# Halo values as dense products, a third output buffer, memory steps moved, and the second scan behind the second low half

**Profiler page.** How to read it: one execution, slowest core, us unless ns; L and a number is a source line. 1 busy time by engine, 2 the same in 40 slices (tenths; PEclk the granted TensorE clock), 3 DMA queues, 4 the chain that set the end, 5 groups by cost and what they waited for, 6 DMA issues and landing times.

```text
span 485.6 us, 7244 instructions; the slowest of 8 cores (481.1 to 485.6 us)
## 1 busy us (share of the span) xinstructions
PE 462.8 (95%) x2846; PEld 404.1 (83%) x2846; DVE 210.9 (43%) x393; ACT 217.0 (45%) x391; POOL 181.9 (37%) x114
## 2 busy tenths in 40 slices
PE   1999999999999997989989999999999999998997
PEld 1888787887787886968988899999999998787776
DVE  2892544453546555343552334444334221524322
ACT  4861564543245644636421547444444742335500
POOL 0021031332115036344921257988888730011300
PEclk9999999999999999868999999999999999999999
DMA  7960562232031123101622655555555699960001
GB/s 176 283 205 0 145 185 105 88 94 80 15 116 45 43 85 97 44 1 43 219 97 77 217 164 181 178 174 177 192 193 176 196 284 334 342 229 38 2 1 44
DMA packets 21882, 65.13 MB, mean 134 GB/s; under 512 B 3164, under 2 KB 6876, under 8 KB 21848
## 3 DMA queue, kind: packets, MB, share of 16 engines
q1 hardware_dynamic: 21848, 64.67, 41.8%
HBM read 62.04 MB, written 0.52 MB: 129 GB/s over the span
## 4 chain that ended last, share of the span: by engine, by line
PE 85%; DVE 5%; POOL 4%; ACT 3%; issue 2%; DMA 1%; SPq 0%; DVEq 0%; POOLq 0%; ACTq 0%
PE ps L1662 13%; PE ps L1663 13%; PE ps L1664 13%; PE ps L2023 9%; PE ps L2118 8%; PE ps L1882 6%; PE ps L1860 3%; PE ps L1690 3%; PE ps L1720 3%; PE ps L1706 2%; PE ps L1767 2%; POOL weights_a L476 1%; PE ps L2103 1%; PE ps L2187 1%; DMA weights_in_a<-in_w 1%
## 5 line engine op out<-in xcount | busy, mean ns | idle before, releaser
L476 POOL TENSOR_TENSOR weights_a<-weights_in_a,weights_a 128x1024 fp32r<-128x1024 f32 x44 | 104.7, 2395 | 123.6 <-ACT weights_a L624 123.4
L1663 PE MATMUL ps<-xl,weights_a 128*128 128x258 f32 (+3 forms) x376 | 112.3, 299 | 0.0
L1663 PEld LDWEIGHTS ps<-xl,weights_a 128*128 128x128 f32 x376 | 71.9, 191 | 1.5
L1662 PE MATMUL ps<-xh,weights_a 128*128 128x258 f32 (+3 forms) x200 | 64.9, 325 | 5.5 <-ACT xw L735 2.5
L1664 PE MATMUL ps<-xh,weights_a 128*128 128x258 f32 (+3 forms) x200 | 62.6, 313 | 0.0
L624 ACT ACTIVATE weights_a<-weights_in_a 128x1024 fp32r<-128x1024 f32 x44 | 46.1, 1055 | 29.0 <-DMA weights_in_a<-in_w 29.0
L1662 PE MATMUL ps<-xl,weights_a 128*128 128x258 f32 (+1 forms) x176 | 50.0, 284 | 0.0
L1664 PE MATMUL ps<-xl,weights_a 128*128 128x258 f32 (+1 forms) x176 | 49.5, 281 | 0.0
L1662 PEld LDWEIGHTS ps<-xh,weights_a 128*128 128x128 f32 x200 | 38.2, 191 | 12.5 <-issue 11.0
L1112 DVE TENSOR_TENSOR split_a<-ps,split_a 128x512 fp32r<-128x512 f32 (+1 forms) x32 | 20.9, 653 | 55.8 <-ACT split_a L643 55.6
L2023 PE MATMUL ps<-weights_a,xh 128*128 128x512 f32 x128 | 34.8, 403 | 10.3 <-ACT weights_a L749 10.3
(11 more groups left out here) (270 smaller groups left out, 948.0 us busy)
## 6 DMA issues: line engine op xcount, KB each, us to landing
weights_in_a<-in_w SPq DMA_DIRECT2D x70, 512.0 KB, 3.9
weights_in_b<-in_w SPq DMA_DIRECT2D x20, 512.0 KB, 3.8
xin<-in_x SPq DMA_DIRECT2D x8, 512.0 KB, 9.0
weights_in_c<-in_w SPq DMA_DIRECT2D x8, 512.0 KB, 8.9
weights_in_a<-in_w SPq DMA_DIRECT2D x16, 128.0 KB, 7.1
vback<-vtok SPq DMA_DIRECT2D x4, 448.0 KB, 3.4
xs<-in_x SPq DMA_DIRECT2D x1, 1032.0 KB, 8.9
weights_in_e<-in_w SPq DMA_DIRECT2D x2, 512.0 KB, 13.8
```

Source lines behind the costliest of these rows:

```text
L476: pool.tensor_tensor(wlo[s][:, :, :], wraw[s][:, :, :], whf[s][:, :, :], ALU.subtract).then_inc(sig(f"w_lo{s}"), 1)
L1662: pe.matmul(dst, whi[s][:, k, :], a, start=(n == 0), stop=False)
L1663: pe.matmul(dst, whi[s][:, k, :], z, start=False, stop=False)
```

**Old kernel.**

| what | before |
|---|---|
| time, median of 3 runs | 490.22 us (488.77 to 538.86) |
| profiled execution | 487.41 us, its slowest core's span 485.6 us |
| TensorE busy | 462.8 us, 95% |
| VectorE, ScalarE, GpSimd busy | 210.9, 217.0, 181.9 us |
| chain that ended last | TensorE 85%, VectorE 5%, GpSimd 4%, ScalarE 3% |

**Computes.**

```python
z = q @ k.T * 64 ** -0.5                       # per head, block of 128 queries
log_a = log_sigmoid(z) + cum[..., -1:] - cum   # cum: cumsum of log_sigmoid(-z) where key < query
y = where(mask, exp(log_a), 0) @ v             # then y * silu(gate)
p = softmax(rmsnorm(q_m) @ rmsnorm(k_m).T * 64 ** -0.5)
y_m = p @ v_m                                  # then y_m * silu(gate)
```

**Patch.** The halo values change sides: the split weights of all 16 halo columns are now loaded and the values of four heads stream against them, 512 columns at a time, into two banks (`ha`, `hb`). Every head then stands in all rows, so `h_sel` picks each head's own in a product of its own (`hy`). Attention outputs rotate through three buffers where there were two. The exponentials, maxima, scalings and reads of the memory attention are put at other steps, and the scan of head 1 for the next unit now stands behind the low half of head 1's weights.

```diff
@@ -106,8 +106,8 @@
          "k30", "qs0", "qs1", "mtok", "k31", "q3", "h1a", "h1b", "mvturn", "sg0", "sg1", "sg2", "ht0", "ht1", "S0a", "S0b",
-         "pv0", "ha", "S1a", "S1b", "S2a", "S2b", "pv1", "T0", "T1", "mg0", "T2", "mg1", "T3", "A0", "A1", "sg3", "T4", "T5",
-         "A2", "pg0", "pg1", "A3", "A4", "A5", "pm0", "pm1"]
+         "pv0", "ha", "hb", "S1a", "S1b", "pv1", "hy", "T0", "S2a", "S2b", "T1", "mg0", "T2", "mg1", "T3", "A0", "A1", "sg3",
+         "T4", "T5", "A2", "pg0", "pg1", "A3", "A4", "A5", "pm0", "pm1"]
@@ -234,10 +234,12 @@
         ysb = [at(f"ysb{n}", 182.5 + 1.03125 * n, [W], F32) for n in range(2)]
+        ysb.append(at("ysb2", 181.25, [W], F32))
...
         h_split = at("h_split", 185.75, [6, 2, 16], F32R)
-        h_y, h_mix, h_low = (at("h_y", 186.5, [PAIRS, 2], F32), at("h_mix", 186.53125, [PAIRS, 2], F32),
-                             at("h_low", 186.5625, [PAIRS, 2, 2], F32))
+        h_y, h_sel = at("h_y", 186.5, [PAIRS, 2], F32), at("h_sel", 186.5625, [16], F32)
+        h_low, h_all = at("h_low", 147, [2 * PAIRS, 64], F32), at("h_all", 149, [2 * PAIRS, 64], F32)
@@ -442,7 +444,7 @@
-            ready(sy, "ha")
+            ready(sy, "hb")
@@ -499,7 +501,7 @@
             def attention_gate(p):
...
                 gated(2 + p)
-                pool.tensor_tensor(ybuf[:, 2 + p, CONV_HALO:], ybuf[:, 2 + p, CONV_HALO:], ysb[p % 2][:, CONV_HALO:],
+                pool.tensor_tensor(ybuf[:, 2 + p, CONV_HALO:], ybuf[:, 2 + p, CONV_HALO:], ysb[p % 3][:, CONV_HALO:],
@@ -598,10 +600,10 @@
                 if u == 13:
+                    memory_scale(2)
+                    weight_lo(B_PG[0])
+                    gate(3)
                     pooling(1)
-                    weight_lo(B_PG[0])
-                    memory_scale(2)
-                    gate(3)
@@ -670,10 +672,11 @@
             def halo_low():
-                ready(sc, "ha")
-                src = bank("ha", slice(0, 32), rows_of(1)).rearrange("d (n s t) -> d n s t", s=2, t=2)[:, :, 0]
-                sc.activation(h_low[0:64, :, :, :].rearrange("d p h t -> d (p h) t"), src, ACT.Copy)\
-                    .then_inc(sig("halo_low"), 1)
+                for n, use in enumerate(("ha", "hb")):
+                    ready(sc, use)
+                    sc.activation(h_low[0:32, 4 * n:4 * n + 4, :],
+                                  bank(use, slice(0, HALF), slice(0, 32)).rearrange("r (n s d) -> r n s d", s=2, d=64)[:, :, 1],
+                                  ACT.Copy).then_inc(sig("halo_low"), 1)
@@ -862,20 +865,18 @@
                 if (u, at) == (11, 0):
                     halo_hi()
-                if (u, at) == (11, 1):
...
                 if (u, at) == (11, 2):
+                    halo_low()
...
                 if (u, at) == (12, 0):
-                    halo_low()
-                if (u, at) == (12, 1):
                     memory_exp(1)
-                    memory_exp(2)
                 if (u, at) == (12, 2):
...
                 if (u, at) == (13, 0):
+                    memory_exp(2)
@@ -1089,10 +1090,10 @@
             def halves(a):
...
-            def products(u):
+            def products(u, heads=(0, 1)):
                 c0 = first_col(u)
-                for h in range(2):
+                for h in heads:
@@ -1118,10 +1119,10 @@
                 ve.wait_ge(sig("y_low"), n + 1)
-                wait(ve, "y_mixed", p - 1)
+                wait(ve, "y_mixed", p - 2)
...
                 for h in range(2):
-                    ins = ve.tensor_tensor(ysb[p % 2][rows_of(h), cols], y[:, h, 0], ylow[0:64, h, :], ALU.add)
+                    ins = ve.tensor_tensor(ysb[p % 3][rows_of(h), cols], y[:, h, 0], ylow[0:64, h, :], ALU.add)
@@ -1168,16 +1169,21 @@
             def halo_sum():
-                ve.wait_ge(sig("halo_low"), 1)
-                y = bank("ha", slice(0, 32), rows_of(0)).rearrange("d (p h s t) -> d p h s t", p=PAIRS, h=2, s=2)
-                low = h_low[0:64, :, :, :]
-                link(ve.tensor_tensor(low.rearrange("d p h t -> d (p h) t"),
-                                      bank("ha", slice(0, 32), rows_of(0)).rearrange("d (n s t) -> d n s t", s=2, t=2)[:, :, 1],
-                                      low.rearrange("d p h t -> d (p h) t"), ALU.add))
+                for n, use in enumerate(("ha", "hb")):
+                    ve.wait_ge(sig("halo_low"), n + 1)
+                    freed(ve.tensor_tensor(h_all[0:32, 4 * n:4 * n + 4, :],
+                                           bank(use, slice(0, HALF), slice(0, 32))
+                                           .rearrange("r (n s d) -> r n s d", s=2, d=64)[:, :, 0],
+                                           h_low[0:32, 4 * n:4 * n + 4, :], ALU.add), use)
+            def halo_out():
+                ready(ve, "hy")
                 for h in range(2):
-                    ins = ve.tensor_tensor(h_y[rows_of(h), :, :], y[:, :, h, 0], low[:, :, h, :], ALU.add)
-                freed(ins, "ha")
-                is_in("ha")
+                    own = rows_of(h)
+                    ins = ve.tensor_copy(h_y[own, :, :],
+                                         bank("hy", slice(0, 16), own).rearrange("d (p h t) -> d p h t", h=2, t=2)[:, :, h])
+                freed(ins, "hy")
+                is_in("hy")
@@ -1306,6 +1312,7 @@
             ve.tensor_copy(behind[:, 0, :], ones)
+            ve.tensor_tensor(h_sel[0:32, :], ident[0:32, 0:16], ident[0:32, 16:32], ALU.add)
@@ -1389,27 +1396,30 @@
                 if (u, at) == (11, 2):
...
                     memory_den(0)
-                if (u, at) == (12, 0):
+                if (u, at) == (11, 3):
...
                 if (u, at) == (12, 1):
+                    memory_den(1)
+                if (u, at) == (12, 2):
+                    pool_read(1)
+                if (u, at) == (12, 3):
+                    halo_out()
                     memory_max(2)
-                if (u, at) == (12, 3):
-                    pool_read(1)
-                    memory_den(1)
                 if (u, at) == (13, 0):
+                    memory_probs(1)
+                if (u, at) == (13, 1):
                     memory_den(2)
-                    memory_probs(1)
                 if (u, at) == (13, 2):
...
                 if (u, at) == (14, 0):
...
                     memory_probs(3)
-                if (u, at) == (14, 1):
...
                     memory_out(1)
+                if (u, at) == (14, 2):
+                    gate_read("sg3", 5)
                 if (u, at) == (14, 3):
-                    gate_read("sg3", 5)
@@ -1428,9 +1438,11 @@
                 if u + 1 < UNITS:
-                    products(u + 1)
+                    products(u + 1, (0,))
...
                 weights_low(u, 1)
+                if u + 1 < UNITS:
+                    products(u + 1, (1,))
@@ -1754,20 +1766,29 @@
-            def halo_values(first, last):
-                if first == 0:
+            def halo_values(n):
+                use = ("ha", "hb")[n]
+                if n == 0:
...
                     emptied(pe, "ht1")
-                    open_bank("ha")
-                for n in range(first, last):
-                    p, h = divmod(n, 2)
-                    e = 8 * (p // 2) + 4 * (p % 2) + 2 * h
-                    for j in range(BLOCKS):
-                        a = h_split[:, j, :, e:e + 2] if j < 6 else behind[:, :, 0:2]
-                        ins = pe.matmul(bank("ha", slice(4 * n, 4 * n + 4)), vst[:, n, j, :], a,
-                                        start=(n + j == 0), stop=(j == BLOCKS - 1), skip_group_check=True)
-                if last == 8:
-                    filled(ins, "ha")
+                open_bank(use)
+                for j in range(BLOCKS):
+                    a = (h_split[:, j, :, :] if j < 6 else behind[:, :, :]).rearrange("p s e -> p (s e)")
+                    a = a if j < 6 else a[:, P - 16:P + 16]
+                    ins = pe.matmul(bank(use, slice(0, HALF), slice(0, 32)), a, vst[:, 4 * n:4 * n + 4, j, :],
+                                    start=(j == 0), stop=(j == BLOCKS - 1))
+                filled(ins, use)
+            def halo_own():
+                emptied(pe, "ha")
+                emptied(pe, "hb")
+                open_bank("hy")
+                for p in range(PAIRS):
+                    ins = pe.matmul(bank("hy", slice(4 * p, 4 * p + 4)),
+                                    h_all[0:32, 2 * p:2 * p + 2, :].rearrange("r h d -> r (h d)"),
+                                    h_sel[0:32, 4 * p:4 * p + 4], start=(p == 0), stop=True, skip_group_check=True)
+                filled(ins, "hy")
@@ -1972,28 +1993,28 @@
                 if here == (11, 1):
                     own(B_PV[0], "pv0", 6, 8, U0)
-                    halo_values(0, 2)
+                    halo_values(0)
                 if here == (11, 2):
-                    halo_values(2, 5)
+                    halo_values(1)
                 if here == (11, 3):
-                    halo_values(5, 8)
```

(15 more changed lines are left out.)

**Outcome.** Faster: a run takes 2.7% less time than it did.

The changed kernel takes 477.74 us (median of 4 runs, 476.93 to 477.97), beside 488.77 to 494.17 us for the kernel before, and its ratio to the kernel before is 0.9726, with a 95% interval of 0.9656 to 0.9796. A second comparison of the same kernel, with more runs, gave 478.5 us against 487.8, ratio 0.9808 [0.9783, 0.9833]. Some executions of every kernel run some per cent longer at a lower clock, as the 538.86 us of the table before does; all times from here on leave them out. So the saving is some 9 us by the closer of the two, up to 13 by the first.

The account below looks back on a forecast made before the run. TensorE was taken to bound the kernel where the change acts. Savings of 13.7 us and a sooner gate read (1.4 us wait), against 2.5 us of costs, gave about 12.7 us less: 477.5 us, between 472 and 484.

Parts of the forecast that it names:

- the narrow products: The 64 four-column halo products, loading 128x128 each, were taken to make TensorE's clock fall to half.
- The products' own time: Halo products on TensorE: 10.08 us busy becomes 16 products of 0.27 us, 4.4 us, saving 5.7 us.
- The clock behind them: TensorE work behind the halo products: 11 us takes about half at full clock, 5.5 us less.
- with the clock kept at full: Condition on TensorE's 11 us of work behind the halo products, for the 5.5 us saving.
- a second step of products: Second step of small products, a cost within the 2.5 us allowed in all.
- one table load of ScalarE more: One extra ScalarE table load, a cost within the 2.5 us allowed in all.
- new waits: ScalarE, VectorE and GpSimd chain must fit in less time; a cost within the 2.5 us allowed in all.
- strongest way to lose: TensorE waits for the exponentials and scan chain in each unit, clock falls all through; no gain, about 493 us.
- 2.5 us for the exponentials: TensorE's 2.5 us wait for eight exponentials before one projection goes, as they are split and moved apart.
- 1.4 us for the gate read: The gate read that TensorE waited 1.4 us for comes sooner.
- The second scan: Second scan behind the low half has slack in every unit and costs nothing.
- the cost term: Allowance of 2.5 us for a second step of small products, one more ScalarE table load and new waits.

**Why the prediction was right, and where a step of it missed.**

**The cause.** The main cause of the gain is the form of the halo products: 64 products of four columns before, 16 of 512 columns and a small product that picks each head's own after. With these dense products alone the old kernel ran at 0.9859 [0.9831, 0.9886] of its time (6.9 us less), and with the four-column products put back into the changed kernel 3.3 us of gain were left. Of the products' part, most is TensorE's clock. In the old kernel the granted clock fell to 0.50 (1.2 of 2.4 GHz) during the 64 products of four columns, on all cores, while the record shows TensorE busy without a gap, loading 128x128 for each. With the same 64 loads and products streaming 128 columns each, the clock stayed at 1.00 in that stretch and the kernel was 5.5 us faster (ratio 0.9887 [0.9852, 0.9922]). The prediction took the narrow products for the cause of the fall; that is shown.

The Trainium skill (TensorE: Matmul & The Clock Gate, "What's actually happening") says that a monitor sets the array's clock by how busy it was of late. Taken by the busy row of the profile, this case does not agree: core 3 of the old kernel shows TensorE busy for 5.60 of 5.60 us, from 204.0 to 209.6, at a granted clock of 0.50. The measurement decides.

**The products' own time.** The prediction let the 10.08 us of products become 16 x 0.27 = 4.4 us, 5.7 less, and counted the pick among the costs. In the trace of core 3 before, the products fill 11.4 us from 198.19 to 209.62, less 1.4 us of other work between them, so 10.0; after, the 16 dense products take 3.8 us, which is 6.2 less, and the pick 1.0. About half of the 5.2 us between 10.0 and 4.8 is clock: at full clock the 64 products and their loads take 7.5 us, as the run with 128 columns shows (8 of them take 0.9 us, with 4 columns or 128).

The Trainium skill (TensorEngine Tiling (Array Packing), "When to Use Tiling") lists a swap of the stationary and the streaming operand, together with column tiling, where the streaming side is 64 columns or fewer. Here the streaming side was 4, and the swap paid as the trace shows, although no column tiling went with it.

**The clock behind them.** 5.5 us were predicted for the work behind at half clock, as half of 11 us. Core 3, from which it was taken, ran at half clock until 216.0 us and again from 219.4 to 222.8. The pieces behind the products that ran at half speed there and at full speed after (two groups of memory scores, the attention scores 1.9 against 1.1, 15 projection matmuls 3.5 against 1.9, and two smaller ones) sum to about 4.5 us, and an attention product group between the products (1.0 against 0.6) brings it to 4.9. So the term was somewhat too large: it halved all of the work, where the two stretches ran at 0.56 and 0.73 on average. Only three of the eight cores (3, 4 and 6) ran at half clock so long; the other five were back at full clock by 215.2 us and stayed there. Cores 0 and 4 of the old kernel, us, busy us by engine (TensorE, its loads, VectorE, ScalarE, GpSimd), granted clock, DMA share, GB/s:

```profile
216.00:224.00 8.00, 5.26 (x45) 4.87 (x42) 6.44 (x13) 6.98 (x21) 0.04 (x1) 1.00 0.00 0
...
216.00:224.00 8.00, 5.44 (x33) 5.04 (x30) 4.47 (x7) 6.42 (x20) 0.00 (x0) 0.79 0.00 0
```

Core 3 was the slowest core of that execution, so it was right to take the term from it.

**What remained: the step that missed.** The prediction reckoned "with the clock kept at full", and allowed 2.5 us in all for a second step of products, one table load of ScalarE more and new waits. These costs came to about 5.5 us on the cores where they were largest. The pick took 1.0 us and the new waits 2.0 (1.4 and 0.6), and five of the eight cores ran at half clock for some microseconds in the same place. Call the length from the first product of the pooling projection in unit 10 to the first of the output projection the stage: it is 53.4 us on the three cores without such a fall, 54.6 on two and 55.9 on three, so the half clock costs up to 2.5 us. The slowest core of the profiled execution, core 2, is not one of the five: it kept 1.00, but entered the stage at 194.18 us where the others did by 191.9. In the other seven executions of the changed kernel the slowest core had a mean clock of 0.992 to 0.996. Core 1 of the changed kernel shows the fall, first in TensorE's instructions (start, us, what, and in brackets the wait before it), then in windows:

```profile
209.44 0.63 PE L1718 MATMUL ps<-cst,mq 128*128 128x128 f32 x4 [1.43 <-DVE split_a L1113]
210.00 1.05 PE L1788 MATMUL ps<-h_sel,h_all 32*128 32x4 f32 x8
210.98 0.66 PE L1846 MATMUL ps<-cst,xw 128*128 128x128 f32 x4
212.26 2.08 PE L1834 MATMUL ps<-km,ybuf 64*128 64x256 f32 x8 [0.62 <-DVE xv L1082]
...
205.00:212.00 7.00, 5.21 (x35) 3.84 (x33) 3.26 (x7) 6.74 (x15) 6.32 (x10) 0.97 0.23 75
212.00:216.00 4.00, 3.74 (x17) 3.01 (x17) 3.41 (x7) 3.43 (x8) 3.27 (x3) 0.50 0.02 4
216.00:220.00 4.00, 4.00 (x27) 3.83 (x25) 0.69 (x1) 1.95 (x6) 0.34 (x1) 0.71 0.00 0
```

The clock falls at 211.5 us, behind the 1.4 us wait and the pick and at the start of the 0.6 us wait. The pick (L1788) is itself eight products of four columns. Whether the waits, the pick or both bring the clock down was not tried. In the old kernel with the dense products alone the pick stood clear of such waits, and no fall followed it on any core.

The new waits come from the chain that now runs through unit 12, here on core 2 (start, us, what; 738 is the exponential, 638 the sigmoid, 645 the high half, 1106 the scan):

```profile
207.78 1.28 ACT L738
...
209.45 1.56 ACT xw L738 x7
211.01 0.49 ACT split_a L645
211.52 1.28 ACT L638
212.81 0.59 ACT ps L638
213.43 1.06 DVE mq L1106
...
215.04 0.60 DVE split_a L1113
215.64 1.19 DVE mq L1106
216.89 0.18 DVE h_y L1183
```

ScalarE loads its table for the exponentials (1.28 us), makes them, then the high half, and loads the sigmoid's table again (1.28 us) before the sigmoid that the scan waits for. Over the whole kernel ScalarE loads a table 14 times where it did 12 times, so two more and not one. The prediction named a table load and new waits among its costs; what it missed is that they sit on the path together, and that the clock falls there as well. Its own strongest way to lose, a wait for this chain in each unit with the clock down all through, came in one unit only.

**The waits that went.** 2.5 us for the exponentials and 1.4 us for the gate read were said to go. Both went, and it was not the products that took them away: with the dense products alone they were still there, with 3.0 and 1.6 us, and with the four-column products put back into the changed kernel they were gone. Taken together, the moved steps, the third buffer and the scan order were worth 3.3 us with the old products and, by the difference of the ratios, about 2.5 us with the dense ones (0.9859 against 0.9808). What each of these did was not parted, but for the scan.

**The second scan.** The prediction said that the scan behind the low half has slack in every unit and costs nothing. With only its place changed the old kernel ran at 1.0019 [0.9998, 1.0039], so it costs at most 1.9 us there, and nothing is not excluded; it took away one wait of TensorE (0.7 us) and lengthened others. In the changed kernel it helps: with both scans together TensorE waited 1.8 us where it otherwise waits 0.6, and all eight cores ran at half clock there instead of five. By time that difference is not resolved (0.9827 [0.9791, 0.9864] against 0.9808 [0.9783, 0.9833]).

**The sum.** 12.7 us less were predicted. The first comparison gave 13.4 (0.9726), with an interval from 10 to 17 us; the longer second one gave 9.4 us (0.9808), 8.1 to 10.6. The savings were sized well: 6.2 us for the products, 4.9 for the clock behind them, 2.5 and 1.4 for the two waits make 15.0, where the prediction's terms make 15.1. The costs of 5.5 us instead of 2.5 leave 9.5; the longest stage is 8.8 us shorter, and the difference was not traced. So by the closer comparison the gain was overrated by about 3 us, the size of the cost term. The time of 477.5 us was met within 1 us both times, and in part by luck: in the second comparison the kernel before ran at 487.8 us and not at the 490.22 from which the prediction started.

**What to carry to other kernels.**

Where a product streams few columns, count both sides: the load is paid anyway, and a run of such products can leave TensorE at half clock for the work behind them although its busy row is full. Put the few columns on the loaded side and stream the large operand, even if a small product must then pick out what is wanted. Read the granted clock by stretch and by core: the same waits cost their own length on one core and up to 2.5 us more on another.

**What the runs showed of the hardware.**

- 64 loads of 128x128 with products of 128 columns took 7.5 us at full clock. Eight of them took 0.90 us, and eight with products of 4 columns 0.89 us, so 32 times the columns cost no time. Loads of 32 columns took 108 ns against 192 for 128.
- The clock fell on every core during the four-column products (on core 3 it was 0.50 from 204.0 to 209.6 us) with no idle time recorded, and stayed at 1.00 on every core with 128 columns.
- In the kernel with the dense products alone it fell to 0.50 near the end of a wait of 3.0 us on three cores, while five cores with the same wait kept 1.00. In the changed kernel it fell to 0.50 around waits of 1.4 and 0.6 us, with the four-column pick between them, on five cores, while three with the same waits kept 1.00. What sets the one apart from the other was not tried.
